# Attention rounds of a two-layer diffusion step: three products in one visit, two probability buffers, first scores earlier

**Trace summary.** The page is one execution under the profiler, slowest core; times in us unless marked ns, Lnnn a source line. Parts: engine busy times, 40 slices in busy tenths (PEclk is TensorE's granted clock), DMA queues, the critical chain, the costliest instruction groups (busy, mean ns, idle before and its releaser), DMA issues.

```text
span 1421.3 us, 20905 instructions
## 1 busy us (share of the span) xinstructions
PE 1403.8 (99%) x8209; PEld 1303.5 (92%) x8209; DVE 919.0 (65%) x1515; ACT 670.9 (47%) x1252; POOL 118.4 (8%) x102
## 2 busy tenths in 40 slices
PE   7999999999999999999999999999999999999998
PEld 4988888898899998999989998899989999999998
DVE  6677565775566676767666875678746675656562
ACT  4746554353544425252536565553445453435251
POOL 0000202320001000000010111041300100000000
PEclk9999999999999999999999999999999999999999
DMA  9665427765347577754335442356343443443431
GB/s 365 193 221 164 139 75 236 210 206 178 104 127 234 205 237 258 242 166 149 120 93 180 122 118 62 103 163 196 116 141 111 123 129 119 127 126 120 132 120 45
DMA packets 191192, 222.97 MB, mean 157 GB/s; under 512 B 11262, under 2 KB 156790, under 8 KB 191094
## 3 DMA queue, kind: packets, MB, share of 16 engines
q1 hardware_dynamic: 191094, 221.64, 49.4%
HBM read 217.58 MB, written 4.03 MB: 156 GB/s over the span
## 4 chain that ended last, share of the span: by engine, by line
PE 95%; DMA 2%; DVE 2%; ACT 1%; SPq 1%; issue 0%; POOL 0%; ACTq 0%; DVEq 0%
PE bank L800 25%; PE bank L801 25%; PE bank L802 25%; PE bank L820 2%; PE bank L821 2%; PE bank L822 2%; PE bank L844 1%; PE seg_ps L1008 1%; PE y_ps L1034 1%; PE y_ps L1024 1%; DMA dts<-in_w_mod_dram 1%; PE seg_ps L1098 1%; PE seg_ps L844 1%; DMA back_rows<-acs_rows 1%; PE y_ps L1098 1%; PE y_ps L1133 1%
## 5 line engine op out<-in xcount | busy, mean ns | idle before, releaser
L1711 DVE TENSOR_TENSOR wlo<-raw,whi 128x1024 fp32r<-128x1024 f32 (+1 forms) x288 | 355.3, 1241 | 206.0 <-ACT whi L1269 204.3
L800 PE MATMUL bank<-ahi,whi 128*128 128x384 f32 (+1 forms) x1280 | 443.5, 346 | 0.9 <-DVE wlo L1711 0.9
L1269 ACT CAST whi<-raw 128x1024 fp32r<-128x1024 f32 (+1 forms) x288 | 296.2, 1035 | 302.5 <-PE bank L802 208.8
L802 PE MATMUL bank<-ahi,wlo 128*128 128x384 f32 (+1 forms) x1280 | 432.9, 338 | 0.0
L801 PE MATMUL bank<-alo,whi 128*128 128x384 f32 (+1 forms) x1280 | 432.8, 338 | 0.0
L800 PE MATMUL bank<-bhi,whi 128*128 128x384 f32 x768 | 264.2, 344 | 1.1 <-DVE tb L2003 1.1
L801 PE MATMUL bank<-blo,whi 128*128 128x384 f32 x768 | 259.4, 338 | 0.0
L802 PE MATMUL bank<-bhi,wlo 128*128 128x384 f32 x768 | 259.3, 338 | 0.0
L800 PEld LDWEIGHTS bank<-ahi,whi 128*128 128x128 f32 x1280 | 241.3, 189 | 11.3 <-issue 8.6
L801 PEld LDWEIGHTS bank<-alo,whi 128*128 128x128 f32 x1280 | 241.4, 189 | 3.5 <-issue 2.9
L802 PEld LDWEIGHTS bank<-ahi,wlo 128*128 128x128 f32 x1280 | 241.1, 188 | 0.0
(11 more groups left out here) (297 smaller groups left out, 1447.8 us busy)
## 6 DMA issues: line engine op xcount, KB each, us to landing
raw<-in_w_mlp_dram SPq DMA_DIRECT2D x128, 512.0 KB, 3.6
raw<-in_w_in_dram SPq DMA_DIRECT2D x104, 512.0 KB, 4.2
raw<-in_w_mod_dram SPq DMA_DIRECT2D x64, 512.0 KB, 6.1
raw<-in_w_ssd_o_dram SPq DMA_DIRECT2D x16, 512.0 KB, 3.4
raw<-in_w_out_dram SPq DMA_DIRECT2D x16, 512.0 KB, 3.4
arena_g<-in_w_mod_dram SPq DMA_DIRECT2D x13, 512.0 KB, 4.7
arena_s<-in_w_mod_dram SPq DMA_DIRECT2D x12, 512.0 KB, 6.4
ahead_rows<-acs_rows SPq DMA_DIRECT2D x12, 512.0 KB, 5.2
```

The source lines that it names most:

```text
L800: nc.tensor.matmul(dst, uh[:, k, tm_cols(m)], hi[k0 + k], start=first and k == 0, stop=False)
L802: ins = nc.tensor.matmul(dst, ul[:, k, tm_cols(m)], hi[k0 + k], start=False, stop=last and k == 3)
L1269: nc.scalar.copy(dst, src).then_inc(hi_ready, 1)
L1711: nc.vector.tensor_tensor(rest, full, top.bitcast(F32), ALU.subtract).then_inc(lo_ready, 1)
```

**Old kernel.**

| what | before |
|---|---|
| time, median of 3 (lowest, highest) | 1423.93 us (1423.45, 1424.67) |
| the profiled execution's own time | 1423.14 us |
| its span | 1421.3 us |
| PE busy | 1403.8 us (99%) |
| DVE busy | 919.0 us (65%) |
| ACT busy | 670.9 us (47%) |
| POOL busy | 118.4 us (8%) |
| share of PE in the chain that ended last | 95% |
| TensorE waiting for the first exponentials before scores (two times) | 1.2 us |
| busy PE in 155 to 250 us, most of it this stage of the first layer | 95.00 of 95.00 us |

**Reference program.**

```python
def token_mixers(h, p, ctx):
    pool_u, q, k, v, z, xbc, dt_raw, gate_logits = in_projection(h, p['w_in'])
    pool_out = pool_mixer(pool_u, p['pool_w'], p['pool_scale'])
    q = rmsnorm(q.reshape(b, L, 8, 64), p['q_norm_g'])
    k = rmsnorm(k.reshape(b, L, 2, 64), p['k_norm_g'])
    attn_out = context_attention(q, k, v, p['attn_sink'])         # 128 context tokens
    # or latent_attention(axial_rope(q), axial_rope(k), v, k_ctx, v_ctx, p['attn_sink'])
    ssd_out, s_f, s_b = ssd_mixer(z, xbc, dt_raw, init_f, init_b, p)
    g_pool, g_attn, g_ssd = jnp.split(jax.nn.sigmoid(gate_logits), 3, axis=-1)
    merged = (g_pool * (pool_out @ p['w_pool_o']) + g_attn * (attn_out @ p['w_attn_o'])
              + g_ssd * (ssd_out @ p['w_ssd_o']))
    return merged @ p['w_out']

def attention(s, v, sink):            # s: masked scaled scores of one query block
    m = jnp.maximum(jnp.max(s, axis=-1, keepdims=True), sink)
    p = jnp.exp(s - m)
    denom = jnp.sum(p, axis=-1, keepdims=True) + jnp.exp(sink - m)
    return (p / denom) @ v

def layer(x, cvec, p, ctx):           # two layers, 384 tokens, D_MODEL 1024
    sh1, sc1, g1, sh2, sc2, g2 = modulation(cvec, p['w_mod'], p['b_mod'])
    h = rmsnorm(x, p['norm1_g']) * (1.0 + sc1) + sh1
    x = x + g1 * token_mixers(h, p, ctx)
    h = rmsnorm(x, p['norm2_g']) * (1.0 + sc2) + sh2
    return x + g2 * (jnp.square(jax.nn.relu(h @ p['w_mlp1'])) @ p['w_mlp2'])
```

**Change tried.** There are two probability buffers, `probs[0]` where `prob` was and `probs[1]` in two rows of `tb`. The loop runs over 13 fillers u. In the middle of filler u TensorE makes the scores of piece u+1, transposes the probabilities of piece u-1 and multiplies those of piece u-2 with the values; nothing of attention stands at the end of a filler except the pooling products. ScalarE and VectorE follow the same order. The scores of piece 0 move from behind the first filler to the middle of the last input unit, `("pool", 3)`, and the exponentials of piece 0 come before the first filler's casts. On ScalarE the copy, the value copy and the exponentials now all stand before `gate_rows` of the same filler. The diff, without the renamed buffer in the exponential and the division:

```diff
@@ -358,7 +358,7 @@
         stage = arena_s[:, 6144:7680].rearrange("p (d n) -> p d n", d=3)
         qT = arena_s[:, 0:1536].rearrange("p (h t) -> p h t", h=4)
         kT = arena_s[:, 1536:2560].rearrange("p (h t) -> p h t", h=2)
-        prob = arena_s[:, 2560:3328].rearrange("p (h t) -> p h t", h=2)
+        probs = (arena_s[:, 2560:3328].rearrange("p (h t) -> p h t", h=2), tb[:, 0:2, 0:T])
         ...
         pu = arena_s[:, 4096:4096 + 4 * PPW].rearrange("p (g t) -> p g t", g=4)
@@ -987,17 +987,6 @@
                             ins = nc.tensor.transpose(qkT_at[n][:, tm_cols(i)], src, ident)
                         ins.then_inc(qkT_done, 1)
 
-                for name, i in IN_ORDER:
-                    gemm_cm(name, i, ahi, alo, 4 * (i % 2), i % 2 == 0, i % 2 == 1)
-                    first_mod2(name, i)
-                    if (name, i) == SUMS_AFTER:
-                        decay_sums()
-                    if name == "xbc" and i >= 2 and i % 2:
-                        x_transposes(i - 3)
-                        x_transposes(i - 2)
-                    if name == "xbc":
-                        qk_transposes({7: (0, 1), 9: (2, 3), 10: (4,)}.get(i, ()))
-
                 def scores(i):
                     t, hp = PAIRS[i]
                     a, b = (384, 512) if t == 0 else (0, 384)
@@ -1014,19 +1003,43 @@
                                                    stop=True)
                     ins.then_inc(scores_ready, 1)
 
+                def first_scores():
+
+                    pe.wait_ge(param_loaded, (l + 1) * 9 * 16)
+                    pe.wait_ge(tri_ready, 3)
+                    pe.wait_ge(qkT_ready, l * 5 + 5)
+                    pe.wait_ge(xtm_ready, l * 10 + 10)
+                    scores(0)
+
+                for name, i in IN_ORDER:
+                    gemm_cm(name, i, ahi, alo, 4 * (i % 2), i % 2 == 0, i % 2 == 1,
+                            between=first_scores if (name, i) == IN_ORDER[-1] else None)
+                    first_mod2(name, i)
+                    if (name, i) == SUMS_AFTER:
+                        decay_sums()
+                    if name == "xbc" and i >= 2 and i % 2:
+                        x_transposes(i - 3)
+                        x_transposes(i - 2)
+                    if name == "xbc":
+                        qk_transposes({7: (0, 1), 9: (2, 3), 10: (4,)}.get(i, ()))
+
                 def prob_transposes(i):
                     t, hp = PAIRS[i]
                     pe.wait_ge(probs_ready, l * 12 + i + 1)
                     if i >= 1:
-                        pe.wait_ge(attn_ready, l * 12 + i)
+                        pe.wait_ge(pT_ready, l * 12 + i)
+                    if i >= 2:
+                        pe.wait_ge(attn_ready, l * 12 + i - 1)
                     for h in range(2):
                         for n in range(1 if t == 0 else 3):
-                            ins = nc.tensor.transpose(y_ps[:, h, tm_cols(n)], prob[:, h, tm_cols(n)], ident)
+                            ins = nc.tensor.transpose(y_ps[:, h, tm_cols(n)], probs[i % 2][:, h, tm_cols(n)], ident)
                     ins.then_inc(pT_done, 1)
 
                 def pv(i):
                     t, hp = PAIRS[i]
                     pe.wait_ge(pT_ready, l * 12 + i + 1)
+                    if i >= 1:
+                        pe.wait_ge(attn_ready, l * 12 + i)
                     vcol = slice(64 * (hp // 2), 64 * (hp // 2) + 64)
                     vals = [val[:, 0, vcol]] if t == 0 else [val[:, 1, vcol], val[:, 2, vcol], kvc[:, 1, vcol]]
                     for n, v in enumerate(vals):
@@ -1060,24 +1073,19 @@
                             pe.wait_ge(attn_ready, l * 12 + 12)
                         gemm_cm(name, i, bhi, blo, 4 if name[0] == "a" else 0, True, True, between=between)
 
-                def half_way(i):
-
-                    if i >= 1:
-                        pv(i - 1)
-                    if i < 11:
-                        scores(i + 1)
-
-                pe.wait_ge(param_loaded, (l + 1) * 9 * 16)
-                pe.wait_ge(tri_ready, 3)
-                fill()
-                pe.wait_ge(qkT_ready, l * 5 + 5)
-                pe.wait_ge(xtm_ready, l * 10 + 10)
-                scores(0)
-                for i in range(12):
-                    fill(between=lambda: half_way(i))
-                    prob_transposes(i)
-                    if 0 <= i - MIX_ROUND < 4:
-                        pool_mix(i - MIX_ROUND)
+                def half_way(u):
+
+                    if u < 11:
+                        scores(u + 1)
+                    if u >= 1:
+                        prob_transposes(u - 1)
+                    if u >= 2:
+                        pv(u - 2)
+
+                for u in range(13):
+                    fill(between=lambda: half_way(u))
+                    if 0 <= u - 1 - MIX_ROUND < 4:
+                        pool_mix(u - 1 - MIX_ROUND)
 
                 def single(g, n):
 
@@ -1475,10 +1483,10 @@
                 def prob_exp(i):
                     n = P if PAIRS[i][0] == 0 else 3 * P
                     act.wait_ge(nbias_ready, l * 12 + i + 1)
-                    if i:
-                        act.wait_ge(pT_done, l * 12 + i)
+                    if i >= 2:
+                        act.wait_ge(pT_done, l * 12 + i - 1)
                     for h in range(2):
-                        nc.scalar.activation(prob[:, h, 0:n], seg_ps[:, h, 0:n], ACT.Exp, bias=nbias[:, h:h + 1], scale=SCALE,
+                        nc.scalar.activation(probs[i % 2][:, h, 0:n], seg_ps[:, h, 0:n], ACT.Exp, bias=nbias[:, h:h + 1], scale=SCALE,
                                              accum_out=den[:, h:h + 1]).then_inc(probs_exp, 1)
                     act.wait_ge(sadd_ready, l * 12 + i + 1)
                     nc.scalar.activation(sexp, sadd, ACT.Exp).then_inc(sexp_ready, 1)
@@ -1527,17 +1535,24 @@
                         if name in GATES and i % 2 == 1:
                             gate_rows(name, i)
 
-                fill()
+                def half_way(u):
+
+                    if u >= 1:
+                        n = 1 if PAIRS[u - 1][0] == 0 else 3
+                        act.wait_ge(pT_done, l * 12 + u)
+                        if u >= 2:
+                            act.wait_ge(pv_done, l * 12 + u - 1)
+                        nc.scalar.copy(probT[:, :, 0:n * P], y_ps[:, :, 0:n * P]).then_inc(pT_ready, 1)
+                    if u >= 2:
+                        attn_round(u - 2)
+                    if u < 11:
+                        prob_exp(u + 1)
+
                 prob_exp(0)
-                for i in range(12):
-                    n = 1 if PAIRS[i][0] == 0 else 3
-                    fill(between=(lambda: attn_round(i - 1)) if i else None)
-                    act.wait_ge(pT_done, l * 12 + i + 1)
-                    nc.scalar.copy(probT[:, :, 0:n * P], y_ps[:, :, 0:n * P]).then_inc(pT_ready, 1)
-                    if i < 11:
-                        prob_exp(i + 1)
-                    if 0 <= i - MIX_ROUND < 4:
-                        pool_round(i - MIX_ROUND)
+                for u in range(13):
+                    fill(between=lambda: half_way(u))
+                    if 0 <= u - 1 - MIX_ROUND < 4:
+                        pool_round(u - 1 - MIX_ROUND)
 
                 attn_round(11)
                 act.wait_ge(rem_ready, l + 1)
@@ -2033,24 +2048,24 @@
                 ahead("xbc", 11)
                 conv((10, 11))
                 ahead("pool", 3)
-                fill()
+                def half_way(u):
+
+                    if u < 11:
+                        head_max(u + 1)
+                    if u >= 2:
+                        attn_rest(u - 2)
+                    if u == 2 or u == 4:
+                        pooled(1 + u // 2)
+                    if u == 4:
+                        decay_columns()
+
                 head_max(0)
-                for i in range(12):
-                    head_norm(i)
-                    if i < 7:
-                        fill()
-                    if i:
-                        attn_rest(i - 1)
-                    if i < 11:
-                        head_max(i + 1)
-                    if 0 <= i - MIX_ROUND < 4:
-                        pool_rest(i - MIX_ROUND)
-                    if i == 1 or i == 3:
-                        pooled(2 + i // 2)
-                    if i >= 7:
-                        fill()
-                    if i == 3:
-                        decay_columns()
+                for u in range(13):
+                    if u < 12:
+                        head_norm(u)
+                    fill(between=lambda: half_way(u))
+                    if 0 <= u - 1 - MIX_ROUND < 4:
+                        pool_rest(u - 1 - MIX_ROUND)
                 attn_rest(11)
                 dve.wait_ge(decay_ready, l * 2 + 2)
                 for e in range(2):
```

(2 more changed lines are left out.)

**Effect.** Run time stayed within half a per cent, up by 0.49%.

The changed kernel takes 1431.97 us (median of 4 runs, 1430.31 to 1432.72) against 1424.3 us for the kernel before (median of 4 runs). The ratio is 1.0049, with a 95% interval of 1.0036 to 1.0062: slower by about half a per cent, 7.7 us by the medians. The profiled execution took 1432.72 us.

The account below looks back on a forecast made before the run. The prediction took TensorE, running filler matmuls back to back, to bound the stage. Minus 1.5, plus 1.3, plus 1.2 made 1.0 us slower, about 1424.9 us, with a range of 1420.5 to 1428.5 us.

Parts of the forecast that it names:

- The first term: TensorE's attention visits, both layers: about seven of 25 breaks per layer in the filler stream vanish, 1.5 us off.
- the second: Second layer's first exponentials: scores wait 2.5 us there, none in the first layer, 1.3 us more than before.
- the third: Waits for the filler's banks, since ScalarE's chain now stands before the Tanh that frees them: 1.2 us more.
- The other side: Merged visits save 0.25 us in each of 24 pieces, exponentials arrive in time: 1419.5 us; over 0.2% faster: 0.18.

**Why the prediction was wrong.**

I forecast 1424.9 us, no change that counts, within 1420.5 to 1428.5 us; measured were 1431.97 us, 7.7 us above the kernel before. The forecast was a sum of three terms: 1.5 us off for breaks in TensorE's stream of filler matmuls that vanish when the products of a piece are made in one visit, 1.3 us for a wait at the second layer's first exponentials, 1.2 us for waits for PSUM banks. The first term had the wrong sign, the second left out the clock, the third was right.

The main cause of the slowdown is double, and its halves are of like size. The early start of attention alone, with separate visits, took 1428.98 us against 1424.69 us, 4.3 us more. The merged visits alone, with the first scores put back behind the first filler, took 1430.18 us against 1425.92 us, also 4.3 us more. Each of the two intervals excludes no change (ratios of at least 1.0024 and 1.0022). The sum of both is more than the 7.7 us of the change; their intervals allow for it.

The early start: I said that the second layer's second scores would wait 2.5 us for the first exponentials where they had waited 0.83 us. The place and the cause were right, and the wait was 3.22 us: VectorE came to the first maximum only at 850.70 us, behind two weight splits. In the first layer I expected no wait and there was none. What I had no term for is the clock. TensorE was idle for 3.22 us; towards the end of that its granted clock fell to 0.50, the 1.2 GHz level, where it stayed for 6.8 us. With 16 throwaway matmuls in the gap the granted clock stayed at 1.00, and that trace gained 2.8 us on the changed kernel's there. All three kernels with the 3.22 us gap (the changed one, the early start alone, and the changed one with the value products first) have the low level there and the one with the gap filled has not, so the gap brought it. The Trainium skill, page "TensorE: Matmul & The Clock Gate", section "HAM oscillation — how this bites in real kernels", says that TensorE's wait for data between two groups of matmuls lets its clock fall, so that the next group starts slow. By that section the traces agree: the wait of 3.22 us came with the low level in three traces of three, and those of 0.4 us (with the throwaway matmuls) and of 0.8 us (before) were not.

What share of the medians the clock has is not shown. With the throwaway matmuls the median was 1433.75 us, no less than the 1431.97 us of the changed kernel, and its timed executions had a lower mean clock than its profiled one. By the mean granted clocks of the executions, an estimate, the changed kernel lost 2.9 us to the clock on average (4 executions), and the kernel before 2.6 us (33 executions on two chips, one of 0.949 left out): it has low stretches too (3.4 us near 23 us in its profiled execution; where the timed ones had theirs is not recorded). The early start alone lost 4.0 us (10 executions), and what remains of its cost without the clock is some 3.4 us. So of the start the wait itself is sure, and the clock's part differs from execution to execution.

The merged visit: this is the step that failed in sign. I took 1.5 us off for breaks of the stream that vanish, from an exit from six transposes that costs 0.085 us, and allowed for the changes of kind inside a visit only by taking 1.5 us out of a span of 1.4 to 2.8 us. In these rows a break's price depends on which kinds of matmul meet. A full visit cost 2.90 us against 2.07 + 0.67 us apart, and the visits of both layers together, with the pooling breaks and without the first two of each layer and the waits for banks, 3.2 us more. Value products fill 64 columns of the array (128*64 in the profile), scores 64 rows (64*128), while transposes, masks and fillers fill all of it. Separate visits went from full to columns to rows to full, three changes; the changed order goes from full to rows to full to columns to full, four. With the value products put first there are three again, and the visit costs 2.70 us. With the first scores put back, that order alone took the time from 1430.18 to 1427.03 us. The rows bear out that the fourth change of shape is what costs: visits with scores gained 0.20 to 0.21 us each by the new order, large and small ones alike, and visits of transposes and value products alone, with two changes in either order, gained 0.05 us. No run changed the shapes and left the order. The Trainium skill, page "TensorEngine Tiling (Array Packing)", section "Key Properties", says that changing the tiling mode makes TensorE drain. By that section the rows agree, at about 0.2 us for the one change that the two orders differ by; that the drain is the reason is the page's word and not measured here.

The gates: I expected 1.2 us of waits for banks, because the Tanh that frees them now stands behind the exponentials. By the costs of the breaks it was 1.3 us: 0.95 us at the pooling products, with the longest wait, 0.52 us, before one in the first layer, and 0.34 us at the start of a filler there. This term was right. With the first scores put back it was 1.9 us, which is part of why the halves add up to more than the whole.

The other side that I named, a saving of 0.25 us for each of 24 merged visits, did not happen in any run: in the better order a full visit costs 2.70 us against 2.74 us apart. (Its 1419.5 us was not worked out either: 24 times 0.25 us is 6.0 us, and the forecast did not say what took it back to 4.4 us below the kernel before.)

In sum, by the two traces: the start 4.7 us, of which about 2.8 us are the clock; the visits 3.2 us; the banks 1.3 us. That is 9.2 of the 9.5 us by which the attention stages of the profiled execution grew; 0.3 us are not assigned. The waits of 1.1 us that went in the first layer's state-space stage and came in the second's cancel. My range was too narrow because it held no term for the clock and gave the visits one sign only.

**What to carry to other kernels.**

When a fully busy TensorE is made to ask for something earlier, follow the backlog of the engines that deliver it, not only their order: putting the first exponentials ahead of other work moved the wait by one piece and made it 3.71 us. Price a wait of some microseconds with the slow matmuls that can come after it, here up to nearly as much again as the wait. When small matmuls of different shapes are joined in one visit, count the changes of shape in a row, ends included, and put those with the fewest changes next to each other.

**What the runs showed of the hardware.**

After the same wait of 3.22 us the low clock held for 6.8 us in the changed kernel, where it began inside the wait, and for 3.4 us with the early start alone, though the same kinds of matmul stood behind it; so the same wait has no fixed price. Shorter waits are not safe either: behind one of 1.46 us the low level came once, and behind those of 1.47, 1.48 and 1.55 us at the same place in three other runs it did not. Whether that wait was the reason was not tested.

A change of shape between small matmuls cost about 0.2 us at the full clock, in visits of four sizes.

The division of the probabilities on VectorE (384 columns) takes 0.41 to 0.42 us for one instruction. In all eight traces, those of the two kernels included, from two to eight of them took 0.90 to 1.07 us. Each of these began while GpSimd added rows of some 400 columns, and GpSimd was busy for over 90% of its time. Four that ran wholly beside GpSimd's products of 16 columns took 0.41 us. That is an agreement in time; the cause was not tested.
